# Start of a projection kernel: the first 1024 tokens' k and q products grouped by rows of the contraction

### Which function is being tuned?

```python
proj = jnp.einsum('bld,de->ble', x, w_in)          # d = 2048
gb, gc, h, z_c, q, k, v, z_a, gate_c, gate_a = jnp.split(proj, SPLIT_OFFSETS, axis=-1)
conv_out, conv_state = short_conv(gc * h, conv_prev, conv_w)
y_c = jax.nn.silu(z_c) * gb * conv_out
o, k_state, v_state = attend_fn(q, k, v)           # window of 128; sample tokens also read cached k, v
y_a = jax.nn.silu(z_a) * o
merged = (jax.nn.sigmoid(gate_c) * (y_c @ w_conv_out) + jax.nn.sigmoid(gate_a) * (y_a @ w_attn_out))
y = layer_norm(ALPHA * x + merged @ w_out, ln_g, ln_b)
```

### What was edited?

The k and q products of blocks 0 and 1 are made for the first and for the second chunk in one group of four banks each, 128 rows of the contraction at a time. Their weights come from a new array that holds the four blocks side by side for every 128 rows, in ring slots 0 to 3; x of chunk 0 and these weights are loaded in 16 pairs of 128 KB each, x of chunk 1 in eight loads of 256 KB. The v weights move to the place of q blocks 0 and 1 in YC. The cached keys and values are loaded in eight pieces, each paced by TensorE's progress in the conv channels, and the second conv channel's weights (ring loads 8 to 11) by quarters and paced in the same way. The attention units of tile 1 come ahead of the sample tile's.

```diff
-UNITS = [(0, j, rp) ...] + [(16, j, sp) ...] + [(t, j, rp) for t in range(1, 16) ...]
+UNITS = [(t, j, rp) for t in (0, 1, 16, *range(2, 16)) for j in range(2) for rp in range(2)]
...
-GROUP = [("k", 0, 1), ("k", 1, 1), ("q", 0, 1), ("q", 1, 1)]
+GROUP = [[("k", 0, n), ("k", 1, n), ("q", 0, n), ("q", 1, n)] for n in range(2)]
...
-    w += [("k", 0, 0), ("k", 1, 0), ("q", 0, 0), ("q", 1, 0), ("group",)] + GROUP
+    for n in range(2):
+        w += [("group", n)] + GROUP[n]
...
+        w0 = RING[:, 0:4, :].rearrange("p s e -> p (s e)").rearrange("p (k b j) -> p k b j", k=16, b=4)
+        wv_ = YC[:, 0:2 * 2048].rearrange("p (b e) -> p b e", b=2)
...
-        RINGLOADS = [(0, p_k, ORD[("k", 0, NCUT - 1)]), (1, p_k, ORD[("k", 1, NCUT - 1)]), (2, p_v, 17), (3, p_v, 17)]
+        RINGLOADS = [(None, p_q, ORD[("q", 1, NCUT - 1)])] * 4
...
-        QUARTERED = range(12, 40)
+        QUARTERED = range(8, 40)
...
-                    for quarter in range(4):
-                        e.wait_ge(d_xq[1][quarter], 16)
-                        for gi, b in zip(GROUP, gb):
-                            wv = slot(gi[1]) if gi[0] == "k" else wq[:, gi[1]]
-                            for kc in range(4 * quarter, 4 * quarter + 4):
-                                ins = e.matmul(bank(b), lhsT=wv[:, kc, :], rhs=xcut(1)[:, kc, :], start=kc == 0, stop=kc == 15)
-                            if quarter == 3:
+                    for kc in range(16):
+                        if n == 0:
+                            e.wait_ge(d_f[kc], 32)
+                        elif kc % 2 == 0:
+                            e.wait_ge(d_x1[kc // 2], 16)
+                        for i, (gi, b) in enumerate(zip(GROUP[n], gb)):
+                            ins = e.matmul(bank(b), lhsT=w0[:, kc, i, :], rhs=xcut(n)[:, kc, :], start=kc == 0, stop=kc == 15)
+                            if kc == 15:
                                 ins.then_inc(p_k if gi[0] == "k" else p_q, 1)
...
-                        e.wait_ge(d_cache, 32)
+                        e.wait_ge(d_cache, 16 * 8)
...
-            x_quarter(0, 0)
-            ring_load(0)
-            for q in range(1, 4):
-                x_quarter(0, q)
-            ring_load(1)
-            q_load(0)
-            q_load(1)
-            for q in range(4):
-                x_quarter(1, q)
-            for b_ in range(2, 8):
-                q_load(b_)
-            ring_load(2)
-            ring_load(3)
+            for kc in range(16):
+                e.dma_start(out=XT[:, 512 * kc:512 * kc + 512], in_=xt_d[:, 512 * kc:512 * kc + 512]).then_inc(d_f[kc], 16)
+                e.dma_start(out=w0[:, kc], in_=w0_d[:, 512 * kc:512 * kc + 512].rearrange("p (b j) -> p b j", b=4)).then_inc(d_f[kc], 16)
+            for k in range(8):
+                lo = 16 * CUTS[1][0] + 1024 * k
+                e.dma_start(out=XT[:, lo:lo + 1024], in_=xt_d[:, lo:lo + 1024]).then_inc(d_x1[k], 16)
+            for b_ in range(2, 8):
                 e.dma_start(out=YC[:, b_ * 2048:(b_ + 1) * 2048], in_=w_d[4 + b_]).then_inc(d_q[b_], 16)
+            for i in range(2):
+                e.dma_start(out=wv_[:, i, :], in_=w_d[2 + i]).then_inc(d_wv, 16)
...
-            e.dma_start(out=YC[:, 4352:8448], in_=ckt_d[:, :]).then_inc(d_cache, 16)
-            e.dma_start(out=vc, in_=cv_d.rearrange("b s e -> s b e")).then_inc(d_cache, 16)
-            for i in range(8, 12):
-                ring_load(i)
-            for q in range(28 * 4):
-                i, quarter = 12 + q // 4, q % 4
+            for q in range(32 * 4):
+                i, quarter = 8 + q // 4, q % 4
...
-                e.wait_ge(p_c, 20 * (q // 16 + 1) + (q % 16) * 20 // 16)
+                if q > 0:
+                    e.wait_ge(p_c, 20 * (q // 16) + (q % 16) * 20 // 16)
+                if q < 8:
+                    if q < 4:
+                        e.dma_start(out=YC[:, 4352 + 1024 * q:5376 + 1024 * q], in_=ckt_d[:, 1024 * q:1024 * q + 1024]).then_inc(d_cache, 16)
+                    else:
+                        e.dma_start(out=vc[:, 4 * q - 16:4 * q - 12, :], in_=cv_d[4 * q - 16:4 * q - 12].rearrange("b s e -> s b e")).then_inc(d_cache, 16)
```

More of the change, by code:

```diff
@@ L23 @@
 HALVES = [(0, 1), (2, 3, 4)]
-UNITS = [(0, j, rp) for j in range(2) for rp in range(2)] + [(16, j, sp) for j in range(2) for sp in range(2)] + \
-        [(t, j, rp) for t in range(1, 16) for j in range(2) for rp in range(2)]
+UNITS = [(t, j, rp) for t in (0, 1, 16, *range(2, 16)) for j in range(2) for rp in range(2)]
 def head(j, half, r):
     return 4 * (2 * j + half) + r
-GROUP = [("k", 0, 1), ("k", 1, 1), ("q", 0, 1), ("q", 1, 1)]
+GROUP = [[("k", 0, n), ("k", 1, n), ("q", 0, n), ("q", 1, n)] for n in range(2)]
 def work_order():
     w = [("setup",)]
-    w += [("k", 0, 0), ("k", 1, 0), ("q", 0, 0), ("q", 1, 0), ("group",)] + GROUP
+    for n in range(2):
+        w += [("group", n)] + GROUP[n]
     w += [("q", b, n) for b in range(2, 8) for n in range(2)]
@@ L109, in build_nc @@
     w_d = din("w", [100, 128, 16 * 128])
+    w0_d = din("w0", [128, 16 * 512])
     wo_d = din("wo", [4, 128, 16 * 512])
@@ L173, in Pn @@
         def Pn(u):
-            odd = YC[:, 15232:16256] if UN[u] < 8 else TABS[:, :]
+            odd = YC[:, 15232:16256] if UN[u] < 12 else TABS[:, :]
             return (odd if UN[u] % 2 else SCR[:, 2080:2592].bitcast(BF16)).rearrange("p (i s) -> p i s", i=4)
@@ L235, in build_nc @@
         d_qs = sem("d_qs"); d_const = sem("d_const"); d_tab = sem("d_tab")
-        d_xq = [[sem("d_xq%d_%d" % (n, q)) for q in range(4)] for n in range(2)]
+        d_f = [sem("d_f%d" % k) for k in range(16)]
+        d_x1 = [sem("d_x1_%d" % k) for k in range(8)]
+        d_wv = sem("d_wv")
         d_x = {n: sem("d_x%d" % n) for n in range(2, NCUT)}
-        d_q = [sem("d_q%d" % i) for i in range(8)]
+        d_q = {i: sem("d_q%d" % i) for i in range(2, 8)}
         d_w = [sem("d_w%d" % i) for i in range(NRING)]
@@ L269, in build_nc @@
         R_CONV, R_Z, R_D, R_WO = 4, 36, (44, 92), 140
-        QUARTERED = range(12, 40)
+        QUARTERED = range(8, 40)
         def ring_ready(e, i):
-            e.wait_ge(d_w[i % NRING], 16 * sum(4 if k in QUARTERED else 1 for k in range(i % NRING, i + 1, NRING)))
+            e.wait_ge(d_w[i % NRING], 16 * sum(4 if k in QUARTERED else 1 for k in range(i % NRING, i + 1, NRING) if k >= 4))
         QV, q_cnt = {}, [0, 0]
@@ L309, in prog_pe @@
                 kind, o_ = it[0], ORD[it]
-                if it in GROUP:
+                if kind in ("k", "q") and it in GROUP[0] + GROUP[1]:
                     continue
                 if kind == "group":
+                    n = it[1]
                     gb = []
-                    for gi in GROUP:
+                    for gi in GROUP[n]:
                         if gi[0] == "k":
@@ L332, in prog_pe @@
                     if kind == "k":
-                        ring_ready(e, b_)
-                        wv = slot(b_)
+                        wv = w0[:, :, b_, :]
                         b = take(XB[it], (a_k, o_), *([(v_ko, b_ + 1)] if n == 4 else []))
@@ L337, in prog_pe @@
                     elif kind == "q":
-                        e.wait_ge(d_q[b_], 16)
-                        wv = wq[:, b_]
+                        if b_ >= 2:
+                            e.wait_ge(d_q[b_], 16)
+                            wv = wq[:, b_]
+                        else:
+                            wv = w0[:, :, 2 + b_, :]
                         k_, val = QV[it]
@@ L348, in prog_pe @@
                     for kc in range(16):
-                        if kind == "k" and n == 0 and kc % 4 == 0:
-                            e.wait_ge(d_xq[0][kc // 4], 16)
-                        elif kind == "k" and n >= 2 and kc == 0:
+                        if kind == "k" and kc == 0:
                             e.wait_ge(d_x[n], 16)
@@ L358, in prog_pe @@
                     off = t * 128 - CUTS[n][0]
-                    ring_ready(e, 2)
-                    ring_ready(e, 3)
+                    e.wait_ge(d_wv, 32)
                     b = take(XB[it], (a_v, o_), *([(v_vo, t - 14)] if t >= 15 else []))
                     for kc in range(16):
-                        ins = e.matmul(bank(b)[:, 0:256], lhsT=xcut(n)[:, kc, off:off + 128], rhs=RING[:, 2:4, kc * 128:(kc + 1) * 128],
+                        ins = e.matmul(bank(b)[:, 0:256], lhsT=xcut(n)[:, kc, off:off + 128], rhs=wv_[:, :, kc * 128:(kc + 1) * 128],
                                        start=kc == 0, stop=kc == 15)
@@ L771, in ring_load @@
                 e.dma_start(out=RING[:, i % NRING, :], in_=src_ap).then_inc(d_w[i % NRING], 16)
[L773 to L777, removed]
-                e.dma_start(out=YC[:, b_ * 2048:(b_ + 1) * 2048], in_=w_d[4 + b_]).then_inc(d_q[b_], 16)
-            x_quarter(0, 0)
-            ring_load(0)
-            for q in range(1, 4):
-                x_quarter(0, q)
-            ring_load(1)
-            q_load(0)
-            q_load(1)
```

(14 more changed lines are left out.)

### Where does the old version spend its time?

One profiled execution on the slowest core, in us unless ns is written; L12 is line 12 of the kernel. 1 busy time (PEld: TensorE's weight loads), 2 busy tenths in 40 slices (PEclk: granted clock), 3 DMA queues, 4 the chain that ended last, 5 costly groups with the idle time before them and its releaser, 6 DMA issues.

```text
span 1809.7 us, 28421 instructions; the slowest of 8 cores (1800.6 to 1809.7 us)
## 1 busy us (share of the span) xinstructions
PE 1768.1 (98%) x9856; PEld 915.0 (51%) x9856; DVE 720.4 (40%) x1856; ACT 393.5 (22%) x1056; POOL 208.8 (12%) x274
## 2 busy tenths in 40 slices
PE   6999979999999999999999999999999999999997
PEld 2466635544554554555444444456666655544443
DVE  0000356777777776444112112122222222245766
ACT  0111224443434433111111111111111111004321
POOL 3000000111111111100000000000000000005433
PEclk9999989999999999999999999999999999999999
DMA  9940643444544445822444444446333333567733
GB/s 149 170 76 1 85 58 59 76 64 66 71 71 70 68 73 76 152 36 36 81 70 70 72 84 83 77 82 114 66 63 66 62 65 69 120 149 208 223 129 116
DMA packets 125032, 159.49 MB, mean 88 GB/s; under 512 B 78880, under 2 KB 96800, under 8 KB 121888
## 3 DMA queue, kind: packets, MB, share of 16 engines
q0 software_dynamic: 39392, 97.34, 33.3%
q1 hardware_dynamic: 85504, 60.35, 14.4%
HBM read 218.66 MB, written 22.42 MB: 133 GB/s over the span
## 4 chain that ended last, share of the span: by engine, by line
PE 96%; DMA 3%; DVE 0%; issue 0%; POOL 0%; DVEq 0%; ACT 0%; ACTq 0%; SPq 0%; POOLq 0%
PE ps L448 26%; PE ps L437 26%; PE ps L353 14%; PE ps L456 13%; PE ps L476 13%; PE ps L363 2%; DMA SCR<-SCR 2%; PE ps L410 1%; DMA RING<-w 1%; PE ps L380 1%; PE ps L325 1%; POOL XT L775 0%; DVE RING L747 0%; PE ps L395 0%; PE ps L389 0%
## 5 line engine op out<-in xcount | busy, mean ns | idle before, releaser
L437 PE MATMUL ps<-XT,RING 128*128 128x512 bf16 (+2 forms) x2560 | 484.4, 348 | 0.0
L448 PE MATMUL ps<-XT,RING 128*128 128x512 bf16 (+2 forms) x2560 | 483.7, 347 | 0.0
L448 PEld LDWEIGHTS ps<-XT,RING 128*128 128x128 bf16 x2560 | 250.5, 98 | 220.1
L437 PEld LDWEIGHTS ps<-XT,RING 128*128 128x128 bf16 x2560 | 244.9, 98 | 221.6 <-issue 15.2
L710 DVE SCALAR_TENSOR_TENSOR SCR<-SCR,ps 128x512 f32<-128x512 f32 (+2 forms) x80 | 48.6, 608 | 482.1 <-PE ps L456 482.1
L353 PE MATMUL ps<-XT,RING 128*128 128x512 bf16 (+2 forms) x768 | 147.4, 355 | 18.7 <-DMA RING<-w 12.4
L507 ACT ACTIVATE SCR<-SCR,nm 128x257 f32<-128x257 f32 (+1 forms) x272 | 133.9, 494 | 124.8 <-DVE nm L630 117.2
L771 POOL DMA_DIRECT2D RING<-w x112 | 59.7, 541 | 724.4 <-PE ps L448 511.7
L556 ACT ACTIVATE SCR<-ps 128x512 f32<-128x512 f32 (+2 forms) x80 | 42.7, 534 | 425.9 <-PE ps L448 425.9
L456 PE MATMUL ps<-YC,RING 128*128 128x512 bf16 (+2 forms) x640 | 130.7, 347 | 0.0
L456 PE MATMUL ps<-QA,RING 128*128 128x512 bf16 (+2 forms) x640 | 130.7, 347 | 0.0
(11 more groups left out here) (132 smaller groups left out, 1308.8 us busy)
## 6 DMA issues: line engine op xcount, KB each, us to landing
RING<-w POOLq DMA_DIRECT2D x112, 512.0 KB, 5.5
y<-RING SPq DMA_DIRECT2D x16, 1024.0 KB, 4.4
RING<-w POOLq DMA_DIRECT2D x112, 128.0 KB, 3.1
XT<-x SPq DMA_DIRECT2D x18, 512.0 KB, 5.7
XT<-xt POOLq DMA_DIRECT2D x8, 512.0 KB, 23.2
YC<-w POOLq DMA_DIRECT2D x8, 512.0 KB, 43.3
YC<-x SPq DMA_DIRECT2D x16, 256.0 KB, 6.5
QA<-x SPq DMA_DIRECT2D x16, 256.0 KB, 6.3
```

The lines of the kernel that those rows point to most:

```text
L437: ins = e.matmul(bank(b)[:, 0:w], lhsT=slot(i)[:, kc, :], rhs=xcut(n)[:, kc, :], start=kc == 0, stop=kc == 15)
L448: ins = e.matmul(bank(b)[:, 0:w], lhsT=slot(i)[:, kc, :], rhs=xcut(n)[:, kc, :], start=kc == 0, stop=kc == 15)
```

### How long did it take before?

| what | value |
| --- | --- |
| median of 3 executions | 1811.13 us (1811.02 to 1813.18) |
| the profiled execution: its own time, span of its slowest core (core 3) | 1811.48 us, 1809.7 us |
| spans of cores 0, 2, 4, 6 | 1800.6 to 1801.4 us |
| spans of cores 1, 3, 5, 7 | 1807.1 to 1809.7 us |
| TensorE busy, share of the span | 1768.1 us, 98% |
| chain that ended last: TensorE, DMA | 96%, 3% |
| conv weights' quarter loads (128 KB), median from issue to landing | 3.1 us |
| TensorE waits in the first 25 us, core 3: for weights, for x | 12.4 us, 5.0 us |

### What did the forecast say?

TensorE bounds the kernel, its start the DMA engines; core 3 gains 12.1 + 1.4 + 5.5 = 19 us, core 0 3.3 + 5.5 = 8.8 us, slowest core near 1792 us, plus 1.8 us: 1794 us, range 1788 to 1802 us.

### What happened to the run time?

About level: a run takes 0.46% less time than it did.

The changed kernel took 1802.88 us (median of 20 runs) against 1811.96 us of the kernel before; the ratio is 0.9954, 95% interval 0.9938 to 0.9969. Runs in which one die took over 1% longer than the other at a lower clock stand in the medians and are left out of the ratio. The profiled execution took 1803.49 us, and its slowest core (core 2) has a span of 1801.8 us. The eight spans, 1800.6 to 1809.7 us before, are now 1797.4 to 1801.8 us: cores 1, 3, 5 and 7, which had the long wait, gained 7 to 10 us, and the others gained 1 to 4 us or lost 1.0 us (core 2).

The account below looks back on a forecast made before the run.

Parts of the forecast that it names:

- The paced caches: First pv: pacing removes 12.1 us wait and 1.4 us slow products on core 3, 3.3 us on core 0.
- The start: Chunk 0's products end at 31 us, 7 us earlier, minus 1.5 us wait: 5.5 us gained on every core.
- the last pair lands at about 30 us: At the start: 4.19 MB needed, landing in order; engines have moved 4.26 MB at 30 us by the same rates.
- The wait for the next q block's weights: After chunk 1's group ends at 45 us, the next q weights land about 1.5 us later.
- The way to slower: At the start: 128 KB loads don't overlap, 32 take 99 us, group ends 61 us later, about 1860 us; slower 0.03.

### Why was the prediction wrong?

The main cause of the measured outcome is that the two halves of the change work against each other. Pacing the loads of the caches gains 12 to 14 us on the cores that had waited longest. The new start, forecast to gain 5.5 us, loses 3 us on the mean of the cores (TensorE's first conv product, behind all q, k and v products, at 201.1 us before and 204.1 us after) and 5.3 us on the slowest, because x and the first weights come in 16 pairs of 128 KB loads, in packets of 1 KB, and the last pair lands at 40.5 us there, not at 30 us. With the old start and the pacing alone (with it the new order of the attention's units) the kernel took 1799.16 us, against 1802.88 us for the whole change; with the new start's order kept and its loads made four times larger it took 1796.04 us.

**The paced caches: right, in sign and size.** The prediction took 12.1 us of wait and 1.4 us of slow products away on core 3, and 3.3 us on core 0, at the first pv (the attention's product of probabilities and v). From the first conv product to the first product of the gated merge behind all conv work, core 3 went from 657.4 to 643.7 us (13.7 us less) and core 0 from 647.7 to 643.6 us (4.1 us less), and no wait at a pv is left in the trace. With the old start and the same pacing the stretch was 643.6 us on both cores.

**The start: wrong. The step that failed is that by the rates of before the engines have moved 4.26 MB at 30 us, "so the last pair lands at about 30 us".** It holds two assumptions. The first is the rate: loads of 128 KB were to move as fast as those of 512 KB. On the slowest core the engines had moved 3.81 MB by 30 us, and reached the 4.19 MB of the 16 pairs at about 32.4 us (30 + 0.38 MB at 158 GB/s). The second is that bytes land in the order of issue, so that 4.19 MB moved are 16 pairs landed. The last pair landed at 40.5 us, 8 us later, when 5.48 MB had been moved; on the core where it came earliest it landed at 36.6 us. After 36 us the last 43 of the 4096 packets of these pairs had still to start, and 362 larger packets of later loads started beside them. The Trainium skill, page "DMA: Bandwidth & Descriptors", section "Why a DMA increments its semaphore by 16 and not by 1", says that a load's engines finish independently and that only the full count means that all its data has landed; the trace agrees, since TensorE began to load the weights of the last pair only at 40.5 us, behind the last of these packets. With loads of 512 KB both assumptions nearly held: 4.16 MB were moved by 30 us, the last pair landed at 31.7 us, and the time came to 1796.04 us, 2 us from the predicted 1794 us. Even there the start gained 3.0 us on the mean (first conv product at 198.1 us), not 5.5 us.

What the lateness is made of is shown in part. With four pairs of 512 KB in packets of 1 KB the kernel took 1798.00 us, with 32 loads in packets of 4 KB 1797.03 us (this pair on a chip whose kernel before took 2 us more). On their slowest cores the last pair's products started at 34.0 and 31.3 us, against 31.9 us with four pairs in packets of 4 KB, so the size of the packets counts for more than the number of loads. With the change's own loads, but the weights' 2 KB rows next to one another in HBM instead of 32 KB apart, it took 1799.94 us, about 3 us less, and the last pair landed 2.7 us earlier on the mean. Holding back all later loads brought it 3.2 us earlier, but made chunk 1's x late by more than it won (1805.65 us). These shares overlap and don't add up to a full account. The Trainium skill, same page, section "Latency and other measured facts", names slow transfers where rows lie large powers of two apart, with figures for copies between HBM tensors and from 512 KiB upward; here 32 KB cost 2 to 3 us with rows of 2 KB, while with rows of 8 KB the last pair landed 1 us behind the same number of bytes of the kernel before, and no run shows why.

**What followed from it.** The start was to gain 5.5 us on every core and lost 3.6 us on core 3, 3.8 us on core 0 and 5.3 us on core 2 (first conv product at 201.3 us before, 206.6 us after). On the mean it missed its forecast by 5.5 + 3.0 = 8.5 us, close to the 8.9 us by which the time missed 1794 us. On core 2 part of this is TensorE's own clock: behind waits of 3.20 and 3.39 us the granted clock fell to 0.67 from 30 to 40 us and 0.89 from 40 to 50 us (means of its levels of 2.4 and 1.2 GHz), and 72 products took 17.58 us, where 80 took 17.43 us in the kernel with four pairs, a pace at which 72 would take 15.7 us. The forecast had no term for these 1.9 us.

**The smaller points.** The wait for the next q block's weights, behind the two groups, was put at 1.5 us and measured 1.0 us on the slowest core; since the groups ended at 56.4 us and not at 45 us, that the two are close is luck. The way to slower, loads that don't overlap at all and a group that ends 61 us later, did not come: 32 loads landed in 40.5 us, not in 99 us. The predicted range ended at 1802 us; the measured median lies just above.

### What carries over to other kernels?

When a load is cut into pieces so that work can start earlier, the end of the last piece decides, not the start of the first: here TensorE began 5 us earlier on the slowest core and finished the same products 5 us later. Before the cut, look in a trace for loads with packets of the smaller size, at what rate they move and whether they land in the order of issue; keep the rows at a size that the profile shows running at the full rate, and cut only as far as the work waiting can use. Loads that nobody needs yet are better issued by the progress of the engine that will need them, above all where a small transfer that this engine waits for shares the DMA engines.

### What did the runs show of the hardware that was not expected?

In the first 30 us the DMA engines, at least as busy, moved 3.81 MB mostly in packets of 1 KB where they moved 4.26 MB mostly in packets of 4 KB, and a load's landing came up to 8 us after the time by which as many bytes had been moved as it and the loads issued before it hold. In the kernel before, with 4 KB packets in the same queue, the load that completed the first 4.19 MB landed at 30.8 us (issued at 5.4 us, 25.4 us to landing), with 4.4 MB moved. On the slowest core 43 of 4096 packets, started after 36 us, held the last pair back. Which of the engines are the late ones, the records do not tell.
